# Hybrid decoder step on 8 cores: late gate/up units in thirds, other orders around the sample state and the transposes, two units moved from the third pass to the fourth

### Which function is being tuned?

```python
    proj = jnp.einsum('btd,dc->btc', h, w_in)
...
    u, conv_new = _causal_conv(x_lru, conv_buf, conv_w, conv_b)
    hs, lru_hT = _rg_lru(u, lru_h0, ga_w, ga_b, gx_w, gx_b, lam)
    y_lru = hs * jax.nn.gelu(g_lru)
...
    z = (jnp.einsum('btr,rk->btk', a_lr, al_w) + al_b).astype(jnp.float32)
    log_a = (jax.nn.log_sigmoid(z) / GLA_TAU).reshape(B, T, GLA_H, GLA_DKH)
...
        o_seg, s = _gla_chunks(q[:, sl], k[:, sl], v[:, sl], log_a[:, sl], s, chunk)
...
    o = o * lax.rsqrt(jnp.mean(o * o, -1, keepdims=True) + RMS_EPS)
    o = o.reshape(B, T, GLA_DV) * gn_g
    y_gla = o.astype(h.dtype) * jax.nn.silu(g_gla)

    mix = jnp.einsum('btc,cd->btd', jnp.concatenate([y_lru, y_gla], axis=-1), w_out)
    h = _layer_norm(DEEPNORM_ALPHA * h + mix, ln1_g, ln1_b)
    ffn = jnp.einsum('btf,fd->btd', jax.nn.silu(jnp.einsum('btd,df->btf', h, wg)) * jnp.einsum('btd,df->btf', h, wu), wd)
    h = _layer_norm(DEEPNORM_ALPHA * h + ffn, ln2_g, ln2_b)
```

### What was edited?

The late blocks are cut anew. For f 4 to 21 the last 1040 tokens (1024 prompt tokens and 16 samples) are three units of 348, 346 and 346 columns instead of 512, 512 and 16; for f 0 to 3 the last 528 are two of 264 instead of 512 and 16. ACT copies the sample columns behind the prompt's for that. Units 13 and 14 of block 0 go from pass 2 to pass 3; 50 weight loads are left of 52. All tiles of the second transposes, and of the first from t = 5, are evicted by ACT, and `a` too. The loads of the second sample state come earlier in SP's queue, its decay before the first gelu, its updates before the first conv and before the statistics. v is evicted ahead of the cast. In the chunk part two scans stand behind the second mask, and LayerNorms and casts move by about one chunk. On POOL the copies of scan ends stand behind the first `ytk`, and weight loads are spread anew.

```diff
     def on_act(L, t):
-        return (t if L == 0 else UIX[t]) % 2 == 0
+        return L == 1 or t >= 5 or t % 2 == 0
...
-    FILL = {2: [(f, 0) for f in range(15)],
-            3: [(15, 0), (16, 0), (15, 1), (16, 1)] + [(f, t) for f in range(17, NF) for t in (0, 1)] + [
-                (f, 1) for f in range(7, 15)]}
+    FILL = {2: [(f, 0) for f in range(13)],
+            3: [(13, 0), (14, 0), (13, 1), (14, 1)] + [(f, t) for f in range(15, NF) for t in (0, 1)] + [
+                (f, 1) for f in range(7, 13)]}
...
-    FLATE = [(f, t) for f in range(4) for t in (3, 4)] + [
-        (f, t) for f in range(4, NF) for t in range(5) if (f, t) not in INNER]
+    FLATE = [(f, t) for f in range(4) for t in (5, 6)] + [
+        (f, t) for f in range(4, NF) for t in (1, 7, 8, 9) if (f, t) not in INNER]
...
-    LOADAT = {(2, "start"): (0, 1), (2, "r0"): (2,), (2, "r1"): (3, 4, 5), (2, "x1"): (6,), (2, "hl"): (7, 8), (2, "y0"): (9, 10),
-              (2, "y1"): (11, 12), (2, "y2"): (13, 14), (2, "y3"): (15, 16),
...
+    LOADAT = {(2, "start"): (0, 1), (2, "r0"): (2,), (2, "r1"): (3, 4, 5), (2, "x1"): (6, 7), (2, "hl"): (8,), (2, "y0"): (9,),
+              (2, "r2"): (10,), (2, "y1"): (11,), (2, "y2"): (12,), (2, "y3"): (13, 14),
...
-              (2, "a2"): 1, (2, "b2"): 1, (2, "a3"): 1, (2, "b3"): 1, (2, "gg0"): 1, (2, "gg1"): 1, (2, "gg2"): 1,
-              (3, "k"): 2, (3, "w0"): 2, (3, "g2"): 1, (3, "t0"): 2, (3, "kt"): 1, (3, "w1"): 2, (3, "a0"): 1, (3, "b0"): 1, (3, "a1"): 1, (3, "b1"): 1,
+              (2, "a2"): 1, (2, "b2"): 1, (2, "a3"): 1, (2, "gg0"): 1, (2, "gg2"): 1,
+              (3, "k"): 2, (3, "w0"): 2, (3, "g2"): 2, (3, "t0"): 2, (3, "kt"): 2, (3, "w1"): 2, (3, "a0"): 1, (3, "b0"): 1, (3, "a1"): 1, (3, "b1"): 1,
...
     def fcols(t):
-        return (512 * t, 512, 512 * t) if t < 4 else (ME, NS, 2048)
+        return (512 * t, 512) if t < 4 else (1536 + 264 * (t - 5), 264) if t < 7 else ((1024, 348), (1372, 346), (1718, 346))[t - 7]
...
         load_vb(1, 0)
+        load_S(1, 0)
+        load_S(1, 1)
         spill_h(11)
         load_x(13)
-        load_S(1, 0)
         spill_h1(1)
         load_r(4)
-        load_S(1, 1)
...
             xmul(n, 3)
+            load_at(n, "hl")
+            ytk(4 * n)
+            load_at(n, "y0")
             for c in range(4):
                 hlast(n, c)
...
-            load_at(n, "hl")
-            ytk(4 * n)
-            load_at(n, "y0")
...
         for n in range(NB):
+            aev(n)
             xl(n, 0)
...
+            vev(4 * n)
             if nx:
                 cast(0, t_of(n + 1, 0))
-            vev(4 * n)
...
-                        cast(1, p + 1)
+                if (i, n) in ((2, 1), (1, 2), (1, 3)):
+                    cast(1, p + 1)
+                if i == 3 and nx:
+                    cast(0, t_of(n + 1, 2))
+            if n < 2:
+                samp_decay(n)
             if n >= 1:
                 cast(1, p + 2)
+            if n >= 1:
+                evA(1, p + 1)
             gelu(n, 0)
...
-            if n < 2:
-                samp_decay(n)
+
+        w.wait_ge(*at("mm", "gg", 3, 3))
+        w.wait_ge(*at("ev", "T", 1, 16))
+        e.activation(out=hT[:, :, TX:TX + NS], in_=hT[:, :, ME:ME + NS], func=AF.Copy).then_inc(*up("act_done", "hTs"))
         evA(1, 10)
...
         for n in range(NB):
-            aev(n)
             if n >= 2:
                 fin(1, p - 1)
+            if n in (1, 2):
+                samp_kv(n - 1, 0)
...
             cums(n, 1)
-            if n in (1, 2):
-                samp_kv(n - 1, 0)
...
             qk(n, 1)
+            if n in (1, 2):
+                samp_kv(n - 1, 1)
             if nx:
                 stats(0, t_of(n + 1, 0))
...
-                if i == 0:
-                    lscan(n, 2)
-                    lscan(n, 3)
-                else:
+                if i >= 1:
                     osg(g - 1)
                     rsum(g - 1)
-                if i == 1 and n >= 1:
-                    fin(1, p + 1)
+                if i == 1:
+                    lscan(n, 2)
+                    if n >= 2:
+                        fin(1, p + 1)
...
                         mix(p + 2)
+                    lscan(n, 3)
...
-                    if n >= 1:
-                        fin(1, p + 2)
+                    if n == 1:
+                        fin(1, p + 1)
                 if i == 3:
...
                     ytev(g - 2)
+                    if n >= 1:
+                        fin(1, p + 2)
```

More of the change, by code:

```diff
@@ L352, in fcols, with ftiles @@
     def fcols(t):
-        return (512 * t, 512, 512 * t) if t < 4 else (ME, NS, 2048)
+        return (512 * t, 512) if t < 4 else (1536 + 264 * (t - 5), 264) if t < 7 else ((1024, 348), (1372, 346), (1718, 346))[t - 7]
+    def ftiles(t):
+        c0, N = fcols(t)
+        return range(c0 // 128, (min(c0 + N, TX) - 1) // 128 + 1)
     DO = list(range(0, 8)) + [16] + list(range(8, 16))
@@ L527, in sync_prog @@
                 *land("ld_gt", "gT", t))
[L528 removed]
+        w.wait_ge(*at("mm", "gu", NF - 1, 9, 1))
         def load_d(ix):
@@ L708, in pool_prog @@
                 rstd(0, t_of(n + 1, 3))
+            load_at(n, "r3")
             ytk(4 * n + 2)
@@ L712, in pool_prog @@
                 rstd(1, p + 3)
+            load_at(n, "r4")
             ytk(4 * n + 3)
@@ L716, in pool_prog @@
             rstd(1, 12 + i)
+        load_f(32)
         w.wait_ge(*at("mm", "wo", 15, 1))
@@ L720, in pool_prog @@
         w.wait_ge(*at("mm", "T", 1, 15))
-        for l in range(34, len(LOADS)):
-            load_f(l)
-            k = l - 34
+        for l in range(32, len(LOADS)):
+            if l > 32:
+                load_f(l)
+            k = l - 32
             if k < 11:
@@ L919, in fgu @@
         def fgu(f, t):
-            c0, N, o0 = fcols(t)
+            c0, N = fcols(t)
             x = LBUF[LOF[f, t]]
             w.wait_ge(*at("wgu", LOF[f, t]))
-            for i in range(4 * t, 4 * t + 4) if t < 4 else (16,):
+            for i in ftiles(t):
                 w.wait_ge(*at("ev", "T", 1, i))
+            if c0 + N > TX:
+                w.wait_ge(*at("hTs"))
             for g in range(2):
@@ L1141, in act_prog, with aev @@
             e.activation(out=dv(CH + c), in_=dv(CH + c), func=AF.Ln, bias=dv(ONE)).then_inc(*up("act_done", "lsp", c))
+        def aev(n):
+            w.wait_ge(*at("mm", "a", n))
+            if n >= 1:
+                w.wait_ge(*at("mm", "z", n - 1, 1))
+            e.activation(out=aT[:, 32:544], in_=ps[32:48, M.bank("a", n), :], func=AF.Copy).then_inc(
+                *up("act_done", "ev", "a", n))
+            if n == 0:
+                w.wait_ge(*at("mm", "as"))
+                e.activation(out=aT[:, 0:32], in_=ps[32:48, M.bank("as"), 0:32], func=AF.Copy).then_inc(
+                    *up("act_done", "ev", "as"))
         def xl(n, c):
@@ L1444, in act_prog @@
             fill(n, "gg0")
-            if n >= 1:
-                evA(1, p + 1)
-            if nx:
-                cast(0, t_of(n + 1, 2))
             gelu(n, 1)
@@ L1564, in dve_prog @@
             *up("dve_done", "dvh"))
-        def aev(n):
-            w.wait_ge(*at("mm", "a", n))
-            if n >= 1:
-                w.wait_ge(*at("mm", "z", n - 1, 1))
-            e.tensor_copy(out=aT[:, 32:544], in_=ps[32:48, M.bank("a", n), :]).then_inc(*up("dve_done", "ev", "a", n))
-            if n == 0:
-                w.wait_ge(*at("mm", "as"))
-                e.tensor_copy(out=aT[:, 0:32], in_=ps[32:48, M.bank("as"), 0:32]).then_inc(*up("dve_done", "ev", "as"))
         def cums(n, hp):
@@ L1746, in fmul @@
             w.wait_ge(*at("ev", "gu", f, t, 0))
-            e.tensor_tensor(out=gst[:, u % 2, :] if inner else gT[:, f, o0:o0 + N], in0=stmp[:, 0:N],
+            e.tensor_tensor(out=gst[:, u % 2, :] if inner else gT[:, f, c0:c0 + N], in0=stmp[:, 0:N],
                             in1=ps[:, M.bank("gu", f, t, 1), 0:N], op=ALU.mult).then_inc(*up("dve_done", "ev", "gu", f, t, 1))
@@ L1930, in dve_prog @@
         for f, t in FLATE:
-            if (f, t) == (9, 2):
+            if (f, t) == (9, 7):
                 w.wait_ge(*at("cast", 1, 15))
```

13 lines of the change are left out of this document (6 added, 7 removed), and 4 rows, old and new, of the table LOADAT.

### Where does the old version spend its time?

How to read it: one execution, slowest core, us unless ns; L and a number is a source line. 1 busy time by engine, 2 the same in 40 slices (tenths; PEclk the granted TensorE clock), 3 DMA queues, 4 the chain that set the end, 5 groups by cost and what they waited for, 6 DMA issues and landing times.

```text
span 925.7 us, 13219 instructions; the slowest of 8 cores (914.2 to 925.7 us)
## 1 busy us (share of the span) xinstructions
PE 801.7 (87%) x4360; PEld 377.5 (41%) x4360; DVE 517.3 (56%) x808; ACT 323.2 (35%) x557; POOL 255.8 (28%) x335
## 2 busy tenths in 40 slices
PE   0678795977689697899999889999999999999993
PEld 0334343533235243444444344444444444444441
DVE  6597779796684636495355356422222226556563
ACT  1457473633634522553542351312112111111111
POOL 4413532353121431312133211211100004343433
PEclk9999699889888898999999999999999999999997
DMA  7997532407328736733545662599964152333211
GB/s 208 183 196 146 142 137 91 112 27 158 93 74 193 152 66 135 149 95 74 122 87 120 144 136 92 172 184 182 181 99 78 24 183 100 95 105 97 89 69 46
DMA packets 50626, 111.85 MB, mean 121 GB/s; under 512 B 7472, under 2 KB 25600, under 8 KB 50048
## 3 DMA queue, kind: packets, MB, share of 16 engines
q0 software_dynamic: 11744, 40.60, 27.8%
q1 hardware_dynamic: 33488, 65.56, 22.6%
q10 hardware_dynamic: 5328, 4.85, 1.6%
HBM read 119.05 MB, written 32.61 MB: 164 GB/s over the span
## 4 chain that ended last, share of the span: by engine, by line
PE 64%; DVE 13%; issue 7%; ACT 7%; DMA 6%; SPq 1%; POOL 1%; DVEq 0%; ACTq 0%; POOLq 0%
PE ps L928 31%; PE ps L1105 17%; PE ps L794 5%; PE ps L767 4%; PE ps L762 3%; DVE s_U L1601 2%; DMA h_d<-s_Rr 1%; DVE s_X L1542 1%; PE ps L777 1%; DMA gla_s<-s_hTf 1%; DMA g_d<-s_gst 1%; DMA s_hTf<-sg 1%; DVE s_bst L1510 1%; ACT s_hTf L1317 1%; DVE s_hTf L1762 1%
## 5 line engine op out<-in xcount | busy, mean ns | idle before, releaser
L928 PE MATMUL ps<-s_hT,s_wgu 128*128 128x512 bf16 (+1 forms) x1760 | 326.4, 342 | 19.2 <-DMA s_wgu<-wgu 5.7
L928 PEld LDWEIGHTS ps<-s_hT,s_wgu 128*128 128x128 bf16 x1760 | 146.8, 98 | 190.0 <-issue 32.6
L1105 PE MATMUL ps<-s_wd,s_gT 128*128 128x512 bf16 (+1 forms) x748 | 161.8, 379 | 1.5 <-DVE s_gT L1747 1.5
L1340 ACT ACTIVATE s_stmp<-ps 128x512 f32<-128x512 f32 (+1 forms) x110 | 56.7, 516 | 182.1 <-PE ps L928 119.8
L762 PE MATMUL ps<-s_hT,s_win 128*128 128x512 bf16 (+3 forms) x488 | 105.2, 370 | 10.6 <-DVE s_hT L1523 3.5
L1747 DVE TENSOR_TENSOR s_gT<-s_stmp,ps 128x512 bf16<-128x512 f32 (+1 forms) x73 | 38.8, 532 | 132.6 <-PE ps L928 119.6
L1105 PEld LDWEIGHTS ps<-s_wd,s_gT 128*128 128x128 bf16 (+1 forms) x748 | 72.6, 97 | 90.4 <-issue 2.5
L620 POOL DMA_DIRECT2D s_wgu<-wgu x52 | 29.3, 564 | 239.2 <-PE ps L928 163.5
L1484 ACT ACTIVATE s_dres<-s_dres,s_rs 128x512 f32<-128x512 f32 (+1 forms) x34 | 25.9, 809 | 142.1 <-POOL s_rs L740 142.1
L1747 DVE TENSOR_TENSOR s_gst<-s_stmp,ps 128x512 bf16<-128x512 f32 x37 | 25.3, 685 | 89.5 <-ACT s_stmp L1340 38.5
L762 PEld LDWEIGHTS ps<-s_hT,s_win 128*128 128x128 bf16 (+1 forms) x488 | 43.1, 101 | 65.8 <-issue 26.9
(11 more groups left out here) (163 smaller groups left out, 1003.5 us busy)
## 6 DMA issues: line engine op xcount, KB each, us to landing
s_wgu<-wgu POOLq DMA_DIRECT2D x52, 512.0 KB, 7.0
h_d<-s_Rr SPq DMA_DIRECT2D x17, 512.0 KB, 5.6
s_dres<-h_d SPq DMA_DIRECT2D x16, 512.0 KB, 3.7
y_p<-s_dres SPq DMA_DIRECT2D x32, 256.0 KB, 2.2
h_d<-s_X SPq DMA_DIRECT2D x15, 512.0 KB, 6.3
s_Rr<-h_d SPq DMA_DIRECT2D x15, 512.0 KB, 5.3
s_X<-xp SPq DMA_DIRECT2D x14, 512.0 KB, 4.7
s_wd<-wd POOLq DMA_DIRECT2D x11, 512.0 KB, 14.1
```

What stands on the lines that cost most here:

```text
L928: m = e.matmul(ps[:, b, 0:N], lhsT=wgu[:, x, g, k, :], rhs=hT[:, k, c0:c0 + N], start=(k == 0), stop=(k == 7))
L1105: t = e.matmul(ps[0:P, b, :], lhsT=gT[:, f, c0:c0 + P], rhs=wd[:, f, 512 * half:512 * half + 512], start=(f == 0), stop=(f == NF - 1))
L1340: e.activation(out=stmp[:, 0:N], in_=ps[:, M.bank("gu", f, t, 0), 0:N], func=AF.Silu).then_inc(*up("act_done", "ev", "gu", f, t, 0))
```

### What were the times without the change?

| | |
|---|---|
| time | 928.83 us, median of 3 (928.21 to 929.60) |
| profiled execution | 927.38 us, span 925.7 us on its slowest core (all: 914.2 to 925.7) |
| busy over the span | PE 801.7 (87%), DVE 517.3 (56%), ACT 323.2 (35%), POOL 255.8 (28%) |
| chain that ended last | PE 64%, DVE 13%, issue 7%, ACT 7%, DMA 6% |
| gate and up matmuls, L928 | 1760, idle before 19.2 us |
| DMA | 111.85 MB, mean 121 GB/s |
| weight units, L620 | 52 loads of 512 KB, 7.0 us from issue to landing |

### What did the forecast say?

Passes 0 to 2 were taken as bound by the chain through ScalarE, VectorE and the queues, the rest by TensorE. Savings of 22.6 through pass 3, 5.5 and 0.7 sum to 28.8, from 928.8 to 900 us; range 888 to 912.

### Did it help?

The edit saved 2.6% of the run time.

The changed kernel takes 904.92 us (median of 4, 901.79 to 906.99) against 928.52 before: ratio 0.9743, interval 0.9708 to 0.9778. Run again on another chip it took 901.55, ratio 0.9716 (0.9696 to 0.9737). In its profiled execution (901.79) the span is 899.8 on its slowest core, here core 0. Some executions of experiments 9 and 10 had a pair of cores at a clock of 0.92 instead of 0.95 and took some 10 us longer; where a time there is called undisturbed, they are left out.

A forecast was written before the change was run, and what follows sets the result against it.

The forecast's parts named there:

- Pass 0: End of pass 0: mask wait some 3 us shorter, decay moved before the first gelu; the end comes 1.6 earlier.
- Pass 1: End of pass 1: 5 us carried in, middle some 8 earlier, a cast before gelu 0; remaining gain about 6.
- Rival (a): Ends of the passes keep their length, moved LayerNorms, cast and gelu taking back the boundary's gain: 912 us, chance 0.12.
- Rival (b): More than summed: no low clock in passes 1 and 2, residual load sooner, earlier start: 890 us, chance 0.10.
- Start of pass 2: Boundary into pass 2: 8.65 wait and 4.80 decay leave, convs 13 to 14 us earlier; running total 19, bounds 13.4 and 21.
- Unit 7: Pass 2: weight load 7 ahead of GpSimd's scan-end copies removes TensorE's 5.66 wait; 6.5 us, bounds 3 and 7.
- End of pass 2: Two units leave and two waits go, but chunk 7's residual is late next; 4 us counted, bounds 1 and 8.
- Pass 3: TensorE-bound, so two added units cost 6.9 us; 1.3 charged for evictions and a copy, 1.3 regained at tile 15.
- Late units: After pass 3: blocks in thirds save 0.25 us for each of 22 f, 5.5, plus 0.7 at the end.
- Rival (c): Late units: weight loads show under short matmuls, 25 ns on each of 992, 24.8 us more: 925, chance 0.02.
- (d): Pass 1: moved sample state lands late and holds gelu 0; 928 us, slower from a landing 2 later, chance 0.03.
- (e): The reorder doesn't do what it says, another wait stands at each place, only late units gain: 928 us, chance 0.03.

The follow-up runs named there:

- experiment 9: Changed kernel with transpose evictions shared between ScalarE and VectorE by the old rule and the `a` copy on VectorE: median 922.46 us, 0.9889 of the kernel before.
- experiment 10: Changed kernel with old eviction sharing, `a` copy on VectorE, and sample state's loads, decays and updates in old places: median 921.68 us, 0.9916 of the kernel before.
- experiment 8: Changed kernel with scans 2 and 3 back ahead of the second mask: 900.43 us, 0.9698 of the kernel before.
- experiment 6: Changed kernel with the sample state's loads, decays and updates in their old places: 908.26 us, 0.9783 of the kernel before.
- experiment 3: Changed kernel with the next tile's LayerNorm ahead of the last output product on VectorE: 898.71 us, 0.9678 of the kernel before.
- experiment 2: Changed kernel with ScalarE's first gelu and square ahead of the cast of chunk p+2, and pass 1's decay moved earlier: 891.17 us, 0.9598 of the kernel before.
- experiment 11: Changed kernel with the scan-end copies back ahead of weight load 8 and y's first norm on GpSimd: 916.40 us, 0.9881 of the kernel before.
- experiment 7: Changed kernel with 15 and 22 units and the old places of units and weight loads: 902.93 us, 0.9725 of the kernel before.
- experiment 12: Experiment 4's kernel with chunk 7's residual load ahead of a spill and chunk 11's transpose behind the first early unit: 879.00 us, 0.9491 of the kernel before.
- experiment 4: Changed kernel with gelu ahead of cast, LayerNorm ahead of last output product, and first state's decay split around pass 0's gelus: 888.07 us, 0.9573 of the kernel before.
- experiment 5: Changed kernel with the late blocks cut as before (512, 512, 16 columns): 908.14 us, 0.9783 of the kernel before.

### Why the prediction came out near, and where its steps failed

The time is 2 to 5 above the forecast, and that it is so near is partly luck: two early steps are 5.3 short, and 3.8 of that come back from later steps that went better than forecast, for reasons that the forecast didn't give. Of its signs, the thirds came at 2.35 as it said, but sample output 1 on the slowest core at 263.5 instead of 257, and the first late unit at 570.3 instead of 568.

**Pass 0 (1.6 shorter forecast, 1.2 longer measured): failed.** The wait for the mask shrank by 2.6 on the slowest cores, as forecast, and experiment 8 shows that this is worth nothing. Taking the decay out from ahead of the first gelu gives 2.1 (experiment 6), and letting the LayerNorm pass the waiting product gives 2.8 (experiment 3). The forecast had the decay held by the state's landing; in fact the decay waits for nothing (109.52, above), and its own 4.8 hold the gelu and the square, and with the square VectorE. The forecast had charged 1.4 for the decay (3 less 1.6), and for nothing behind the gelu.

**Pass 1 (a running 6, measured 0.7): failed.** The step named the right instruction, the cast of chunk p+2 ahead of gelu 0, and the right cause, a LayerNorm moved behind the last mask; it then still counted "the remaining gain at the end" as about 6. Experiment 2 measures what it takes: 4.6 in pass 1 for the cast with the decay, and 5.3 in the end of pass 2 for the cast alone, where the forecast did not look for it. Rival (a), the ends of the passes keep their length, is what happened in passes 0 and 1; it was wrong on pass 2. Rival (b), more than summed, has fallen as a whole, as the gain is 24 to 26 and not 39; only its end of pass 2 (8) came near.

**Start of pass 2 (13 more, measured 13.1): the size was right, the reason only half.** The wait and the decay are gone, but the wait would have gone by the other edits too (experiments 6 and 10): the state's own edits are worth 5.7 of the 13.1 there and the evictions 3.3, and with both undone the distance is still 7.7 shorter than before (44.2 against 51.9).

**Unit 7 (6.5, measured 5.6): right.** Its load no longer stood behind the copies, and it loses nothing when they go back ahead of load 8 (experiment 11). What the step put at nothing was the rest of GpSimd's queue: the copies behind it, "both needed later", are 10.5 in the end of pass 2 when they stand in front of load 8.

**End of pass 2 (4, bounds 1 to 8, measured 7.2): mis-sized.** By experiment 7 the two units and the loads' new places make 9.1 there, above the upper bound. The residual of chunk 7 is indeed what is late next, but TensorE waits only 3.98 for it on the slowest core of the kernel after, its timeline:

```profile
345.56 6.15 PE L942 MATMUL ps<-s_hT,s_wgu 128*128 128x512 bf16 x16 [3.98 <-DVE s_Rr L1563]
```

Experiment 12 took the same wait away in experiment 4's kernel.

**Pass 3 (6.9 longer, measured 5.5): near.** The two units cost what was forecast, 7.0 (experiment 7). Against them stood only TensorE's 1.27 for tile 15, and that was used up by the 1.3 charged for the evictions. TensorE's other waits in the first 151 us of this pass also fell, from 7.1 idle to 2.1 (150.90 - 148.81).

**Late units (6.2 with the end, measured 5.6, and 5.9 by experiment 5): right.** 25 ns for each matmul of 16 columns, 2.3 to 2.7 above the columns for the others, nothing of the weight load shown under 264 to 348 columns. The forecast's quotient 3.45/16 is 215.6, not 215.8; the 2.5 that it took from it is what the 264-column units show (112.5 against 110). Rival (c), and the rule of the Trainium skill's "TensorE: Matmul & The Clock Gate", section "Back-to-back issue gap", that stood beside it, do not hold here: its 131 ns for a pair at 512 columns stand against 215.6 measured, and a pair at 346 columns takes 146.9 ns, 2.7 above its columns.

**Rivals (d) and (e)** are excluded: the decay waits for nothing in passes 0 and 1, and undoing a single part costs 6 or more in four of six cases.

The parts don't add up. Undone one at a time they cost 6.2, 6.2, 0.8, -1.7, about 10 and 15.3, some 37 in all, where the whole change gives 24 to 26. Two edits remove the same wait (6 and the rest), and one that delays (scans, casts) is paid for by another that was made with it (copies, evictions). The forecast's sum was closer than its steps because the missing 5.3 of the pass ends were met by 2.4 more than forecast in pass 2 (25.9 for 23.5) and 1.4 less to pay in pass 3; the late units gave 0.6 less.

What stays open: which edit brings the state load forward in experiments 6 and 10, what share the copy of `a` has in experiment 9, and what the new places of the casts, of v's eviction and of the first LayerNorms are worth each, which weren't tried alone.

### What carries over to other kernels?

An instruction that waits costs what stands behind it on its in-order engine, and again what stands behind the operations that those feed: ask of each moved instruction not how long it is but when its input comes, compared with the one it now stands in front of. Here a cast of 1.06 us ahead of a gelu cost 5 in pass 2, and nearly 10 with pass 1, where a decay stood beside it; four copies of one column ahead of a norm and a weight load cost 15. Look at the last wait of every stage after the change, not only at the wait that the change removes; the two cheapest edits of this study (the cast behind the gelu, the LayerNorm ahead of the product) come straight from two bracketed numbers in the timeline.

### What did the runs show that was not expected?

Moving one order alone looks useless or harmful where the pair of moves is a gain: scans behind the mask shorten TensorE's longest wait of pass 0 by 2.7 and the pass by nothing (experiment 8), and the same scans moved without the copies of their ends cost 15.3 (experiment 11). A matmul of 16 columns took 25 ns, nearly four times the 6.7 ns of its columns, in the kernel before and in experiment 5 (late stretch 159.0 both times), and at 346 columns the matmuls keep a pace of 146.9 ns although each brings its own weight load.
